# Other slots and smaller groups for late weight loads in a two-layer hybrid trunk

**Profiler page.** The page is one execution under the profiler, slowest core; times in us unless marked ns, Lnnn a source line. Parts: engine busy times, 40 slices in busy tenths (PEclk is TensorE's granted clock), DMA queues, the critical chain, the costliest instruction groups (busy, mean ns, idle before and its releaser), DMA issues.

```text
span 2151.7 us, 36205 instructions; the slowest of 8 cores (2144.5 to 2151.7 us)
## 1 busy us (share of the span) xinstructions
PE 2110.4 (98%) x11480; PEld 1071.4 (50%) x11592; DVE 1419.9 (66%) x1953; ACT 849.5 (39%) x1359; POOL 349.5 (16%) x449
## 2 busy tenths in 40 slices
PE   6999999999999999999999999999999899999998
PEld 3555454545454545444444455555555444444443
DVE  5876665666565656643333487787888569888873
ACT  5641111111111111113333366666676655554541
POOL 2410000000000000000000043333333411111112
PEclk9999999999999999999999999999999999999999
DMA  7816240305242300338884255455444676676643
GB/s 218 200 43 108 48 79 20 58 20 80 40 77 39 59 20 21 82 92 221 235 233 149 30 119 106 101 109 106 89 102 99 141 194 188 173 206 183 179 129 138
DMA packets 155869, 243.90 MB, mean 113 GB/s; under 512 B 12737, under 2 KB 115169, under 8 KB 152866
## 3 DMA queue, kind: packets, MB, share of 16 engines
q1 hardware_dynamic: 136706, 163.41, 27.2%
q0 software_dynamic: 18976, 78.16, 19.4%
HBM read 202.56 MB, written 88.24 MB: 135 GB/s over the span
## 4 chain that ended last, share of the span: by engine, by line
PE 95%; DMA 2%; issue 1%; DVE 1%; ACT 1%; SPq 0%; POOL 0%; DVEq 0%; ACTq 0%; POOLq 0%
PE D L362 41%; PE D L411 21%; PE D L381 11%; PE D L493 10%; PE D L452 8%; PE D L432 3%; DMA XS<-xin 1%; PE D L394 1%; PE D L348 1%; DMA WZ<-wz 1%; DMA CVB<-CVd 0%; DMA Sd<-CA 0%; PE D L485 0%; ACT CVB L650 0%; DVE CVB L904 0%
## 5 line engine op out<-in xcount | busy, mean ns | idle before, releaser
L362 PE MATMUL D<-HN,WA 128*128 128x512 bf16 (+2 forms) x4550 | 896.7, 357 | 4.4 <-ACT HN L568 1.4
L362 PEld LDWEIGHTS D<-HN,WA 128*128 128x128 bf16 x4608 | 450.5, 98 | 439.2 <-issue 5.0
L411 PE MATMUL D<-HN,WAB 128*128 128x460 bf16 (+4 forms) x2304 | 468.6, 358 | 0.0
L411 PEld LDWEIGHTS D<-HN,WAB 128*128 128x128 bf16 x2304 | 220.2, 98 | 202.4
L452 PE MATMUL D<-HN,WZ 128*128 128x512 bf16 x1024 | 231.4, 383 | 8.8 <-DMA WZ<-wz 6.4
L381 PE MATMUL D<-WOA,GT 128*128 128x512 bf16 (+1 forms) x1030 | 230.6, 379 | 1.5 <-issue 0.2
L777 DVE TENSOR_TENSOR PC<-D,XV 128x512 f32<-128x512 f32 (+2 forms) x144 | 91.5, 635 | 202.0 <-PE D L362 201.9
L786 DVE SCALAR_TENSOR_TENSOR AA<-PC,PAR,AA 128x512 f32<-128x512 f32 (+2 forms) x288 | 200.4, 696 | 30.0
L1111 POOL TENSOR_TENSOR ACC<-ACC,CVS 128x1024 f32<-128x1024 f32 x64 | 163.9, 2562 | 293.5 <-DVE CVS L860 292.9
L588 ACT ACTIVATE SZA<-D 128x512 f32<-128x512 f32 (+2 forms) x144 | 79.5, 552 | 329.4 <-PE D L362 329.4
L581 ACT ACTIVATE XV<-D 128x512 f32<-128x512 f32 (+2 forms) x144 | 79.5, 552 | 327.7 <-PE D L362 327.7
(11 more groups left out here) (97 smaller groups left out, 1776.8 us busy)
## 6 DMA issues: line engine op xcount, KB each, us to landing
CVd<-CVS SPq DMA_DIRECT2D x256, 128.0 KB, 2.4
CVB<-CVd SPq DMA_DIRECT2D x128, 256.0 KB, 4.4
XS<-xin SPq DMA_DIRECT2D x32, 512.0 KB, 5.5
XR<-xin SPq DMA_DIRECT2D x32, 512.0 KB, 6.2
H2d<-H SPq DMA_DIRECT2D x32, 512.0 KB, 7.0
OB<-H2d POOLq DMA_DIRECT2D x32, 512.0 KB, 4.3
out<-OB POOLq DMA_DIRECT2D x31, 512.0 KB, 4.5
WA<-wa POOLq DMA_DIRECT2D x15, 1024.0 KB, 14.8
```

The source lines that it names most:

```text
L362: ins = e.matmul(bank, lhsT=WA[j % 4][:, wi, kc, :], rhs=HN[:, kc, TOFF[t]:TOFF[t] + TLEN[t]], start=(kc == 0), stop=(kc == KC - 1))
L411: ins = e.matmul(bank, lhsT=WAB[j % NWAB][:, h, kc, :], rhs=b_view(j, t, HN[:, kc]), start=(kc == 0), stop=(kc == KC - 1))
```

**Starting point.**

| what | value |
|---|---|
| time, median of 3 (2154.75 to 2278.84) | 2155.57 us |
| time of the profiled execution | 2152.77 us |
| its span, slowest of 8 cores | 2151.7 us (2144.5 to 2151.7) |
| granted TensorE clock, all cores | 0.996 to 0.997 |
| PE busy | 2110.4 us, 98% |
| DVE, ACT, POOL busy | 66%, 39%, 16% |
| z projections (L452), PE busy | 231.4 us in 1024 matmuls, idle before them 8.8 us |
| WZ loads, issue to landing, min / median / max | 4.1 / 9.3 / 22.7 us |

**Reference program.**

```python
def mixer_conformer_conv(h, w_in, conv_w, conv_b, ln_g, ln_b, w_out):
    proj = jnp.einsum("btd,de->bte", h, w_in)                 # (B, T, 3*D_INNER)
    ua, ub, z = jnp.split(proj, 3, axis=-1)
    u = ua * jax.nn.sigmoid(ub)                                # GLU
    v = jax.nn.silu(layernorm(causal_dwconv(u, conv_w, conv_b), ln_g, ln_b))
    return jnp.einsum("bte,ed->btd", jax.nn.silu(z) * v, w_out)
```

**Change tried.** The z weights of chunks 8 to 11 were one group, in the two buffers of VT. Now chunks 8 and 9 are in the first of them, 10 and 11 in the first buffer of WAB, and 12 and 13 in the second buffer of VT. There are six late groups in place of five, each with its own semaphore and its own wait. The first of the new groups is issued in the chunk loop at j = 15. SyncE waits for the last z weights to land before it starts the upper half of the output weights.

```diff
-WZ_LATE = [[4, 5], [6, 7], [8, 9, 10, 11], [12, 13], [14, 15]]
+WZ_LATE = [[4, 5], [6, 7], [8, 9], [10, 11], [12, 13], [14, 15]]
...
         WZ = [at(f"WZ{i}", [KC, 128], BF16, o) for i, o in enumerate(
-            [202752 + 2048 * i for i in range(4)] + [102912 + 2048 * i for i in range(4)] + [111104 + 2048 * i for i in range(4)]
-            + [98816 + 2048 * i for i in range(2)] + [191232 + 2048 * i for i in range(2)])]
+            [202752 + 2048 * i for i in range(4)] + [102912 + 2048 * i for i in range(4)] + [111104 + 2048 * i for i in range(2)]
+            + [98816 + 2048 * i for i in range(2)] + [115200 + 2048 * i for i in range(2)] + [191232 + 2048 * i for i in range(2)])]
...
-        d_wzl = [sem(f"d_wzl{i}") for i in range(5)]
+        d_wzl = [sem(f"d_wzl{i}") for i in range(6)]
...
                     e.wait_ge(s_pu, 2 * NT * j)
                     for jz in WZ_LATE[j - 14]:
                         load_wz(jz, d_wzl[j - 14])
+                if j == 15:
+                    e.wait_ge(s_cw, 4 * (JC - 1))
+                    for jz in WZ_LATE[2]:
+                        load_wz(jz, d_wzl[2])
                 for t in range(NT):
                     for qd in quads_at(j, t):
                         add_cv(qd)
-            e.wait_ge(s_cw, 4 * JC)
-            for jz in WZ_LATE[2]:
-                load_wz(jz, d_wzl[2])
             e.wait_ge(s_pu, 2 * NT * JC)
             for jz in WZ_LATE[3]:
                 load_wz(jz, d_wzl[3])
+            e.wait_ge(s_cw, 4 * JC)
+            for jz in WZ_LATE[4]:
+                load_wz(jz, d_wzl[4])
             for qd in range(4 * (JC - 2) + 1, 4 * (JC - 1)):
                 add_cv(qd)
             e.wait_ge(s_ur, NTN * JC)
-            for jz in WZ_LATE[4]:
-                load_wz(jz, d_wzl[4])
+            for jz in WZ_LATE[5]:
+                load_wz(jz, d_wzl[5])
...
             e.wait_ge(s_ut, NTN * JC)
             e.wait_ge(d_wobb, 64)
+            e.wait_ge(d_wzl[5], 32)
             load_wob(1)
             for qd in range(4 * (JC - 1), 4 * JC):
                 store_cv(qd)
```

**Predicted.** TensorE was taken as the bound, with one long hole at the ninth z projection. Hole 6.4 plus slow clock 1.9 gave 8.3 us, less 1 for new waits: 7.3 off 2155.6, so 2148.3 us, range 2145 to 2154.

**After the run.** The kernel needs nearly the same time, 0.44% less.

The changed kernel took 2145.89 us (median of 6 runs, 2144.55 to 2576.37), and the ratio to the kernel before is 0.9956 with a 95% interval of 0.9942 to 0.9969: 0.44% faster, about 9.5 us.

What follows compares the result with a forecast made beforehand.

Steps and rivals of the forecast that it cites:

- the hole and its clock: TensorE's 6.4 us wait before the ninth z projection, plus 1.9 us of matmuls at lower clock; both should go, 8.3 us.
- the new wait on GpSimd: Wait for chunk 14's fourth diagonal build, ending about 1652.6, 1.7 us before GpSimd's next sum; claimed to hold nothing up.
- the 1 us taken off: Deduction from the 8.3 us for new waits at chunk 14's projection and behind the convolution reloads, 1 us in all.
- a second wait for z weights put at nothing: Wait before chunk 12 on TensorE; the prediction counted only the one long hole, at the ninth z projection.
- up to 1 us at chunk 14: Chunk 14's projection would start at about 1709.5 with weights still issued only at 1701.7: at most 1 us of wait.
- a worse wait for ScalarE behind the late reloads of the convolution: Delayed output weights and SyncE's stores would meet the reloads, where TensorE already waits 1.7 us; within the 1 us deducted.
- the 5 to 8 estimated: Estimated landing time in us of chunk 14's weight loads when alone; earlier loads took 4.1 at quickest, 9.3 in the middle.
- the late issue at 1688.3: Chunk 8's z weight loads go out then because GpSimd first waits for VectorE's last diagonal build; part of the 6.4 us hole.
- the output weights started at 1699.1: Their upper half starts into the same transfers as the z weights; named with the 6.4 us hole, without its own size.

**Why the prediction was right in its cause and short in its sum.**

**Main cause.** TensorE no longer waits for z weights. A z projection is eight matmuls, one chunk of 128 channels for 512 tokens, and the ninth is the first that needs chunk 8. Before, TensorE stood before it on every core, 3.2 to 6.4 us in one piece, and ran the next three projections in 6.9 to 8.1 us where 5.4 is normal, because the clock had fallen; on three cores there was a shorter wait before the thirteenth (chunk 12) as well (0.5 to 1.6 us). After, no core waits for z weights and the granted clock stays at 1.00. The stretch from the first z projection to the first output matmul fell from a mean of 100.6 us over the eight cores to 93.3.

On the core that was slowest in each profile this stretch fell from 104.12 to 94.41 us, by 9.7 us. The kernel's timed executions fell by 9.5 us, and that the two numbers are so close is in part chance: the two profiled executions are only 7.5 us apart (2151.7 and 2144.2 us), since the slowest core after the change came to its first z projection 2.0 us later (1682.84 us against 1680.87; over all cores of both profiles that moment lies between 1679.9 and 1682.9).

**Right: the hole and its clock.** The prediction put them at 6.4 + 1.9 = 8.3 us. On the slowest core before, in the TensorE timeline:

```profile
1691.84 5.38 PE L452 MATMUL D<-HN,WZ 128*128 128x512 bf16 x24
1703.59 7.29 PE L452 MATMUL D<-HN,WZ 128*128 128x512 bf16 x24 [6.37 <-DMA WZ<-wz]
1710.72 0.62 PE L432 MATMUL D<-UR,CW 128*128 128x128 bf16 x8
1711.18 1.90 PE L452 MATMUL D<-HN,WZ 128*128 128x512 bf16 x8
1712.91 0.62 PE L432 MATMUL D<-UR,CW 128*128 128x128 bf16 x8
1714.03 1.90 PE L452 MATMUL D<-HN,WZ 128*128 128x512 bf16 x8 [0.49 <-ACT SZB L645]
```

And on the slowest core after:

```profile
1693.81 10.60 PE L452 MATMUL D<-HN,WZ 128*128 128x512 bf16 x48
1704.25 0.62 PE L432 MATMUL D<-UR,CW 128*128 128x128 bf16 x8
1704.71 1.90 PE L452 MATMUL D<-HN,WZ 128*128 128x512 bf16 x8
1706.45 0.62 PE L432 MATMUL D<-UR,CW 128*128 128x128 bf16 x8
1706.90 1.90 PE L452 MATMUL D<-HN,WZ 128*128 128x512 bf16 x8
```

From the start of the sixth z projection to the next convolution after the eleventh it was 18.88 us before (1691.84 to 1710.72) and 10.44 after (1693.81 to 1704.25): 8.44 us less.

**Right: the new wait on GpSimd costs nothing.** GpSimd now waits for a diagonal build of VectorE before it issues the loads of chunks 8 and 9; the build ends in time for its next sum, which starts 26.5 us before the first z projection in both profiles.

**Wrong: the 1 us taken off, and a second wait for z weights put at nothing.** From the 8.3 us the prediction took off 1 us for new waits: up to 1 us at chunk 14, whose weights are now wanted sooner, and a worse wait for ScalarE behind the late reloads of the convolution. So it came to 8.3 - 1 = 7.3 us, 2148.3 us. The kernel gained 9.5 us, and 8.6 on a second chip: all of the 8.3, and more.

- At chunk 14 no core waits. Its loads landed in 4.8 to 5.5 us on the slowest core, at the low end of the 5 to 8 estimated.
- Behind the reloads the slowest core waited 1.74 and 0.19 us before, 1.34 and 0.18 after. Over all eight cores that wait did grow, from a mean of 0.4 us to 0.7, since four cores have it in place of two; but not by 1 us, and not on the core that sets the time.
- A gap of 0.66 us between the projections of chunks 11 and 12 is gone (2.85 us from start to start before, 2.19 now). The trace puts 0.49 us of it down to ScalarE, and the prediction's sum has it at nothing. It was a wait for z weights too: the output of ScalarE that the projection needs was done at 1707.9, while the sixth load landed at 1713.6, 0.4 us ahead of the projection. On two other cores the same wait was put down to the load, with 1.6 us.

Over the 9.71 us of the whole stretch on the slowest cores, then, 8.44 are the hole and its clock, 0.66 the gap before chunk 12, and 0.60 the third group of projections with its waits for ScalarE (22.79 to 22.40 us and 3.69 to 3.48). Where the prediction had -1 there stood +1.3. In the mean of all eight cores the stretch fell by 7.3 us, the number predicted; but the prediction was added up from the slowest core's rows, for the slowest core's time, and that agreement is luck.

**The size of the miss.** The time in the result, 2145.9 us on the first chip, lies at the low end of the range of 2145 to 2154 us, and one execution, 2144.55, below it. On a second chip, where the kernel before took 2152.1 us instead of 2155, the same change came to 2143.6. The range was set from one chip's time and was too narrow below.

**Incomplete: why the hole was there.** The prediction named the late issue at 1688.3 and the output weights started at 1699.1 without saying what each is worth. Kernels with only parts of the change, each against the kernel before on the same chip, show three causes that hide each other: that chunks 8 to 11 were waited for as one group of four, that the upper half of the output weights was started without waiting for the last z weights, and that chunks 8 and 9 were issued in a row with the others, one chunk later than they could be.

| | group of four | group split | split, chunks 8 and 9 early |
|---|---|---|---|
| output weights at once | 0 | +1.3 us | -5.0 us (with the exchange of slots) |
| output weights held | -1.0 us | -6.7 us | -8.6 us (-8.2 with the old slots) |

The -1.0 and the +1.3 are within the spread of the executions. Six loads issued in a row land one behind the other. Split alone, TensorE waits less at chunk 8 and up to 6.1 us for chunk 12. Output weights held alone, chunk 12 is in time but TensorE still waits 2.4 to 5.4 us for the group of four. With both, 6.7 us of the 8.6 are there, and the early issue of two loads brings the other 1.9. With early issue and split but the output weights at once, a hole of 0.7 to 2.9 us before chunk 14 remains. The exchange of slots brought nothing that can be seen; the kernels with and without it ran on different chips.

**Not settled.** After the change four of eight cores wait 0.7 to 1.7 us for ScalarE, behind a late reload of the convolution, and they are the four slowest (2143.2 to 2144.2 us, the others 2139.2 to 2141.1); before, two cores did. These four also came to their first z projection late, so the wait is only a part of their distance: the slowest is 4.0 us behind core 1, of which 1.8 us were there at the first z projection (1682.84 against 1681.08) and 2.2 came in the stretch after it (94.41 against 92.16 us). Whether holding back the output weights brings the wait about was not tried by itself. With the whole change but without that hold two cores had it, at 0.7 and 0.6 us, on another chip, so it doesn't hang on the hold alone. Nor is it settled why the timed executions of the first chip gained 9.5 us where its profiled executions are 7.5 us apart and the second chip gained 8.6.

**What to carry to other kernels.**

When a wait ends on a group of loads from one queue, look at how far apart they land: the consumer pays for the last of the group, and to split the group only moves the wait to a later load if the queue as a whole is late. List for each load when it lands and when it will be wanted once the present hole is closed; that showed here that chunks 12 and 14 would be the next ones. A large transfer that nobody needs yet belongs behind the small ones that are about to be needed, and such a hold can look worthless when tried alone (1.0 us, within the noise) and be worth about 8 us once the group is split (2153.4 to 2145.4 us). After a fix, look also for a smaller wait of the same kind that the trace has put down to another engine: here one of 0.66 us behind the large one.

**What the runs showed of the hardware.**

The clock's fall after a hole is not a fixed cost. With the change but without the hold on the output weights, core 5 waited 2.48 us and ran the next eight matmuls in 1.90 us as ever, at a granted clock of 1.00; core 4 waited 2.88 us and took 3.18 us, with 0.65 granted over the next 3.8 us, a mix of the two levels of 1.2 and 2.4 GHz. In the kernel before, the three projections after holes of 3.2 to 6.4 us took 1.5 to 2.7 us longer, and not in the order of the holes: 7.99 us after a hole of 5.62, but 7.29 after one of 6.37. And a shorter hole can cost more: in the kernel before with only the output weights held, core 1 waited 2.43 us, less than the 2.48 that cost nothing above, and ran the next three projections in 7.03 us in place of 5.4.
